# Hybrid-attention MoE layer: first four experts' early tokens as steps 0 and 1, placed between the routing of the last two tiles

### What does this kernel compute?

```python
x = x + concat(rms(oa), rms(ob)) @ w_out
t = rms(x)                                     # 1056 tokens x 1024
g = argmax(t @ w_rg + b_rg)                    # 1 of 4 groups
e1, e2 = top2((t @ w_re + b_re)[g])            # 2 of the group's 8 experts
w = softmax([v1, v2]) * softmax_prob(g)
for e in all 32 experts:                       # FF = 256
    y[tokens of e] += (silu(t @ w_gate[e]) * (t @ w_up[e]) * w) @ w_down[e]
out = x + y
```

### What does the change do?

Experts 0 to 3 get another layout of the same 384 places. Their first 64 places each make steps 0 (experts 0 and 1) and 1 (experts 2 and 3); their last 32 places each make step 2. Only tokens of the first seven tiles may stand in the first 64 places: the count that the late tiles' ranks start from is raised to at least 64 for these four experts (`counted`). The table of steps 0 and 1 is made and read by itself from the early tiles, and their gathers read only rows of the early tiles. PE does steps 0 and 1 between the parts of the late tiles' routing; most of `keep_busy` goes. The tables of steps 2 to 23 are read after the late tiles, as before. Experts 0 to 3 now all end at step 2, so the places of experts 7 to 10 come free there.

```diff
 def expert_of(s, q):
+    if s < 3:
+        return q if s == 2 else 2 * s + q // 2
     return (4 * s + q) // 3
 def last_step(e):
-    return (3 * e + 2) // 4
+    return 2 if e < SPLIT else (3 * e + 2) // 4
...
             load_expert(5)
+            sp_.wait_ge(s_h2o[0], 16 * 5)
+            sp_.wait_ge(s_t2, 2 * NT)
+            load_expert(6, (0,))
+            sp_.wait_ge(s_tab, 2)
+            load_expert(6, (1,))
             sp_.wait_ge(s_free, 1)
-            sp_.wait_ge(s_h2o[0], 16 * 5)
-            load_expert(6)
+            load_expert(6, (2,))
...
-            for s in range(2):
-                gather(s)
+            gather(0)
+            for r in range(2):
+                pool.wait_ge(s_r[r], NT)
+            gather(1)
             pool.wait_ge(s_bx, 1)
+            pool.wait_ge(s_slot, 3)
+            pool.wait_ge(s_h2o[0], 16 * 5)
             gather(2)
...
             find_slots(0, EARLY)
+            row_masks(0, 2 * EARLY, in_row)
+            first_blocks()
             residual(LAST, 1, 7)
-            row_masks(0, 2 * EARLY, in_row)
+            block_masks(0, 2 * EARLY, in_block, hot_block, s_in, 2)
+            tt_(counted, ps[:, EARLY * NE:EARLY * NE + NE], ahead, ALU.max)
...
+            dve.wait_ge(s_tab, 1)
+            slots_out(0, 2, bank(1, 0, 4))
             norm_row(LAST)
...
-            last_out(1, 0, 4)
+            last_out(1, 0, 2)
             pe.wait_ge(s_mb, 1)
-            positions(0, EARLY).then_inc(s_cum, 1)
-            last_out(1, 4, KD).then_inc(s_op, 1)
-            keep_busy(17)
+            positions(0, EARLY, bank(0))
+            last_out(1, 2, KD).then_inc(s_op, 1)
+            keep_busy(3)
+            pe.wait_ge(s_in, 1)
+            for n in range(2 * EARLY):
+                ins = mm(bank(1, 0, 4), in_row[:, n], first_block[:, n].rearrange("p a c -> p (a c)"),
+                         start=(n == 0), stop=(n == 2 * EARLY - 1))
+            ins.then_inc(s_tab, 1)
+            pe.wait_ge(s_in, 2)
+            early_tables(0, 7)
             pe.wait_ge(s_h2, NT)
             for half in range(2):
                 turn_h2(LAST, half, 6 + half)
-            keep_busy(3)
+            early_tables(7, 11)
             router(LAST)
...
+            rows_t(0)
+            turn_logits(LAST)
+            gate_up(0)
+            pe.wait_ge(s_mb, 2)
+            positions(EARLY, NT, bank(7))
+            gate_up(1)
+            pe.wait_ge(s_in, 3)
+            for n in range(4):
+                ins = mm(bank(5, 0, 2 * NB), late_row[:, n], late_block[:, n].rearrange("p a c -> p (a c)"),
+                         start=False, stop=(n == 3))
+            ins.then_inc(s_tab, 1)
+            pe.wait_ge(s_hta, 1)
+            hidden_t(1)
+            pe.wait_ge(s_slot, 4)
+            down(0)
+            rows_t(2)
             pe.wait_ge(s_bx1, 1)
             mm(ps[0:1, 7 * 512:7 * 512 + P], bexp, ident, start=True, stop=True).then_inc(s_bx2, 1)
-            rows_t(0)
-            for s in range(NSTEP):
+            down(1)
+            gate_up(2)
+            rows_t(4)
+            hidden_t(2)
+            for s in range(3, NSTEP):
                 gate_up(s)
-                if s >= 1:
-                    down(s - 1)
+                down(s - 1)
```

### Where does the old version spend its time?

How to read it: one execution, slowest core, us unless ns; L and a number is a source line. 1 busy time by engine, 2 the same in 40 slices (tenths; PEclk the granted TensorE clock), 3 DMA queues, 4 the chain that set the end, 5 groups by cost and what they waited for, 6 DMA issues and landing times.

```text
span 916.1 us, 15328 instructions
## 1 busy us (share of the span) xinstructions
PE 883.5 (96%) x5953; PEld 456.2 (50%) x5953; DVE 353.6 (39%) x985; ACT 336.9 (37%) x944; POOL 111.3 (12%) x89
## 2 busy tenths in 40 slices
PE   9899999999998999999999999999999999999995
PEld 6355454444466555666666555583333333333332
DVE  2522226343266465555554555762111111111130
ACT  1432432333457576665665556111111111111110
POOL 4723200000000000000000000001222222222111
PEclk9999999999999999999999999999999999999998
DMA  9864332221075010110201322997999999999942
GB/s 351 339 226 138 123 130 93 92 80 58 25 292 182 17 69 24 47 69 1 70 24 47 112 96 93 396 380 301 367 387 391 385 392 393 389 394 384 378 131 34
DMA packets 38616, 181.00 MB, mean 198 GB/s; under 512 B 8528, under 2 KB 10480, under 8 KB 23952
## 3 DMA queue, kind: packets, MB, share of 16 engines
q1 hardware_dynamic: 29088, 160.09, 44.5%
q0 software_dynamic: 6912, 17.32, 7.7%
q10 hardware_dynamic: 2544, 2.61, 0.8%
HBM read 155.05 MB, written 32.80 MB: 205 GB/s over the span
## 4 chain that ended last, share of the span: by engine, by line
PE 87%; DVE 5%; DMA 2%; issue 2%; ACT 2%; SPq 0%; DVEq 0%; ACTq 0%
PE ps L2305 18%; PE ps L1829 18%; PE ps L2137 10%; PE ps L2323 9%; PE ps L2073 6%; PE ps L2039 5%; PE ps L2053 5%; PE ps L2288 3%; PE ps L1883 2%; DMA arena<-in_x 2%; PE ps L2237 2%; PE ps L1820 1%; PE ps L2102 1%; PE ps L1959 1%; PE ps L1931 1%
## 5 line engine op out<-in xcount | busy, mean ns | idle before, releaser
L1829 PE MATMUL ps<-arena 128*128 128x512 f32 x440 | 195.3, 598 | 7.5 <-DVE arena L1401 4.0
L2305 PE MATMUL ps<-arena 128*32 128x512 f32 x1536 | 170.4, 594 | 0.8 <-ACT arena L1223 0.8
L1829 PEld LDWEIGHTS ps<-arena 128*128 128x128 f32 x440 | 82.5, 190 | 110.9 <-issue 109.9
L2137 PE MATMUL ps<-arena 128*128 128x512 f32 x224 | 114.6, 595 | 0.2 <-DVE arena L1510 0.2
L2305 PEld LDWEIGHTS ps<-arena 128*32 128x32 f32 x1536 | 47.3, 109 | 105.5 <-issue 104.4
L1101 ACT ACTIVATE arena<-arena 128x256 f32<-128x256 f32 (+6 forms) x144 | 83.0, 576 | 15.5 <-DVE arena L1558 15.1
L2323 PE MATMUL ps<-arena 128*32 128x512 f32 x768 | 87.0, 592 | 0.6 <-ACT arena L1246 0.6
L1475 DVE COPY arena<-ps 128x256 f32<-128x256 f32 (+2 forms) x108 | 46.6, 431 | 97.8 <-PE ps L2053 97.0
L1558 DVE CUSTOM_DVE_ANT_0 arena<-ps,arena 128x256 f32<-128x256 f32 (+6 forms) x144 | 74.9, 540 | 1.8 <-PE ps L2039 1.7
L1778 DVE SCALAR_TENSOR_TENSOR arena<-ps,arena 128x256 f32<-128x256 f32 x24 | 11.6, 484 | 160.3 <-ACT arena L1240 160.3
L796 POOL DMA_INDIRECT arena<-h_rows,arena x24 | 25.1, 1046 | 369.3 <-DVE arena L1727 351.8
(11 more groups left out here) (196 smaller groups left out, 969.9 us busy)
## 6 DMA issues: line engine op xcount, KB each, us to landing
arena<-in_wexp SPq DMA_DIRECT2D x92, 1024.0 KB, 23.4
arena<-in_x SPq DMA_DIRECT2D x18, 512.0 KB, 6.6
arena<-in_w_in SPq DMA_DIRECT2D x7, 1024.0 KB, 9.4
arena<-in_xT SPq DMA_DIRECT2D x9, 512.0 KB, 6.0
x_scaled<-arena SPq DMA_DIRECT2D x4, 1024.0 KB, 7.8
x_sums<-arena SPq DMA_DIRECT2D x4, 1024.0 KB, 8.7
arena<-x_scaled SPq DMA_DIRECT2D x8, 512.0 KB, 4.1
arena<-x_sums SPq DMA_DIRECT2D x4, 1024.0 KB, 4.7
```

The source lines that it names most:

```text
L1829: ins = mm(bank(b), lhs[:, k], weights_of(ps_, name, k), start=(start and k == 0), stop=(k == 3), skip_group_check=not start)
L2137: ins = mm(bank(6), turned[t % 2][:, c], w_out[:, c, 512 * n:512 * n + 512], start=(c == 0), stop=(c == KD - 1))
L2305: ins = mm(bank(s % 2)[u:u + UNIT], xgt[:, s % 2, k, u:u + UNIT], stored(expert_of(s, q), k * 512), start=(k == 0), stop=(k == KD - 1), ti ...
```

### How fast was the old version?

| | us |
| --- | --- |
| median of 3 runs | 917.06 |
| the profiled execution, its span | 917.92, 916.1 |
| PE busy | 883.5 (96%) |
| DVE busy, ACT busy | 353.6, 336.9 |
| PE gate and up matmuls (L2305), x1536 | 170.4 |
| PE down matmuls (L2323), x768 | 87.0 |
| expert weight loads, x92 of 1024 KB, issue to landing | 23.4 |

### What was predicted before the run?

It took PE's idle holes in the 60.6 us before step 3 as the bound, the rest keeping its length if weights arrive. Step 3 starting 6 us early, less 0 to 2 us for late weights, gave 912 us, 904 to 919.

### Did it help?

Run time went up by 1.2%.

The changed kernel takes 928.0 us, the median of 4 runs (927.32 to 929.65), against 916.49 us before (with a fourth run beside the three above): a ratio of 1.0122, 95% interval 1.0101 to 1.0143. It is slower by 11.5 us; the forecast was 912 us, 904 to 919.

A forecast was written before the change was run, and what follows sets the result against it.

The forecast's parts named there:

- The early steps shorten the front, step 3 begins 6 us early: Between output projection and step 3: two steps moved into PE's holes; step 3 begins at about 647 to 648 us.
- The sum: Front timeline added up from 593.4 us: first gather issued at about 600, landed at 608; step 2's gather lands at 634.
- The late logits wait behind the first gather: In the front, part of the 921 us case: gathers over 10.6 us hold up late logits, PE idles, its clock falls.
- The refills start some 15 us later, the last weights come 8 to 12 us later: Weight loads: places of experts 7 to 10 come free together at step 2's end, some 15 us later; last weights 8 to 12.
- That uses most of their slack and costs 0 to 2 us: End of the steps, where DMA engines have room (0.33): late last weights use most of their slack, costing 0 to 2 us.
- The strongest way to the other side: slow gathers, a falling clock and late weights, 921 us: Gathers over 10.6 us among loads, PE idle, clock falling, last experts' weights stalling PE: 921 us; slower overall given 0.17.

### Why was the prediction wrong?

The main cause of the slowdown is the late refill of the weight ring, the seven places that each hold an expert's weights until its last step has used them. In the changed kernel experts 0 to 3 all end at step 2, so the first of their places is filled again from 650 us instead of 629, and the DMA engines are idle for 16.3 us between 612 and 650 us instead of 6.1. With this late refill alone put into the kernel before, without any early step, the DMA engines lost the same 16.3 us, and it took 929.6 us against 916.7, a ratio of 1.0134 (1.0112 to 1.0156). The other way round, the changed kernel with 7.8 MB less to load, of the down weights of experts 7 to 14, took 913.4 us, while the same cut moved the kernel before by nothing (916.9 us, ratio 0.9999).

Point by point:

- *The early steps shorten the front, step 3 begins 6 us early.* Right in kind, too large: step 3's gate began at 651.6 instead of 654.0 us. Counted from the end of the output projection, which came 1.4 us later in that execution, the front, the stretch from there to step 3's gate, took 56.7 us instead of 60.4, 3.7 us less. The sum had the first gather land 8 us after its issue, and it took 10.9; step 2's rows could be transposed at 637.3 us, not at 634; and from 598 to 612 us the granted clock was 0.52, near the lower of PE's two levels, 1.2 GHz. With the weights in time the whole change was worth 3 us (913.4 against 916.7), about two thirds of them in the front; the rest lay behind the start of the last step, and no run shows why.
- *The late logits wait behind the first gather.* They did, until 612 us. Taken ahead of it, together with a new order of the parts behind them, step 3 began 55.4 us after the output projection instead of 56.7, and the kernel took 925.4 us, 2.6 less.
- *The refills start some 15 us later, the last weights come 8 to 12 us later.* Right for the last load, 11.8 us. The refill itself began 21 us later, and its first load landed 17.8 us later.
- *That uses most of their slack and costs 0 to 2 us.* This is the step that failed: the price of late weights, 0 to 2 us, was 13.8. The slack was read off the end, where the DMA engines have room (0.33 of 875 to 900 us before). But the share of a window tells when the loads end, not how near each one comes to its matmul. The least slack before was 2.2 us, at the down weights of expert 29, and 4.3 us at those of expert 25; the last load of all had 10.3. So nearly all of the shift became waiting: PE waited 2.8, 2.1 and 4.3 us before three `down`s, and worked at a lower granted clock behind two of them (0.68 and 0.67), 5.34 instead of 3.6 us each: 12.6 us together. From step 3's gate to step 23's, the last, the time grew from 233.3 to 247.0 us.
- *The strongest way to the other side: slow gathers, a falling clock and late weights, 921 us.* In the main they came: the gathers took 10.9 and 8.7 us, and the clock fell. But the weights alone cost more than the 9 us by which this case lay above the forecast, and they were not late at the last experts but at experts 17, 21 and 25 of 0 to 31.

Why the lead matters at all: in the steps the ring is not what sets the pace of the loads. The DMA share is 1.02 in both kernels, and the time from issue to landing grew in the kernel before from 12.2 us (issues from 640 to 660 us) to 35.4 (800 to 820 us). PE frees places faster than they are filled, and lives on the lead with which the steps begin, the time by which a load lands before PE reads it. At the first refill this lead was 36.9 us before and 16.8 after: the load landed 17.8 us later, and PE read it 2.3 us sooner.

The order of the loads decides who waits. With the down weights of every fourth expert ahead of gates that are needed later the changed kernel took 925.0 us; with the late routing ahead as well 922.2; with all loads in the order of need 918.3 us, level with the kernel before (1.0012, 0.9999 to 1.0026). In the trace of that one the steps from 3 to 23 still took 239.6 us instead of 233.3, and a front 5.0 us shorter than before made up for most of it. The order of need by itself did nothing for the kernel before (916.9 us, 1.0001). No version was faster than the kernel before with its work complete, and none kept the early steps with a refill as early as before, so what they would be worth then is known only from the run with less to load.

### What carries over to other kernels?

Where transfers run ahead of the matmuls through a ring, compare for each load its landing with the start of the matmul that reads it, and take the least difference as the slack; neither the wait list (empty while the lead lasts) nor the share of the last window shows it. If the DMA engines are full in the loop, count what a change in front of it takes from them: a place held longer is paid for late in the loop, once the slack is gone. And rearranging who uses a buffer also rearranges when it comes free; look at that before the work that the rearranging was for.

### What did the hardware show besides?

PE's clock fell while PE was busy all the time. Windows of the changed kernel, then of the kernel before:

```profile
590.00:598.00 8.00, 8.00 (x41) 5.28 (x40) 7.02 (x24) 1.65 (x4) 0.00 (x0) 1.00 1.01 423
598.00:612.00 14.00, 12.21 (x68) 11.45 (x68) 2.69 (x6) 0.60 (x1) 3.09 (x2) 0.52 1.02 418
```

```profile
598.00:604.00 6.00, 5.57 (x55) 5.03 (x54) 3.84 (x16) 0.81 (x2) 0.00 (x0) 1.00 1.00 395
604.00:609.00 5.00, 5.00 (x47) 4.99 (x47) 3.35 (x19) 1.49 (x2) 0.00 (x0) 0.66 1.02 425
```

The clock stood at 0.64 from 598 to 600 us, with PE busy for all of it; the idle time of the second row comes later, before 610 us. In both kernels the fall follows a string of narrow table matmuls: 28 records of 4 columns and the first of 44 in the changed kernel, 28 of 48 columns in the kernel before. Busy time in such a row is no sign that the clock stays. With six wider matmuls (128 columns) put among the first table's 14 products, 28 records, the clock held until 600 us and fell then; that the narrow ones bring the fall is not shown.

A wait can cost more than itself. After waits of 2.8, 4.3 and 4.6 us for weights the next 32 records took 5.34 us at a granted clock of 0.67 to 0.68, after 1.5 and 2.1 us they took 3.65 at 1.00. The Trainium skill, "TensorE: Matmul & The Clock Gate", section "HAM oscillation — how this bites in real kernels", describes a kernel whose waits for DMA between groups of matmuls bring each group back at the lower clock. The rows here agree, with 1.7 us lost behind each of the three longer waits.

A gather of 128 rows took 10.9 us from issue to landing among the loads of weights, and 5.8 us with 6 MB of them held back (one gather each). The Trainium skill, "DMA: Bandwidth & Descriptors", section "Issuing engines are not separate DMA queues", says that transfers started by different engines run on the same DMA engines and interleave. The two gathers, which GpSimd issues among SyncE's loads, agree with that.
